# Layer 1's modulation products moved from the front into layer 0's attention, and another order of work where layer 0's experts end

## The chip, the cores and the metric

The kernel runs on one core of a Trainium2 chip. The metric is the device time of one execution in microseconds, as the median of several runs. The core has five engines that run side by side and wait for each other by semaphores: TensorE (PE) multiplies matrices, VectorE (DVE), ScalarE (ACT) and GpSimd (POOL) do elementwise work, and SyncE (SP) issues nearly all the transfers (DMA), on one queue.

## The reference

One step of a diffusion backbone with two layers, over 512 latent tokens (`x_sample`) and 128 context tokens (`x_prompt`), of width 1024. What matters here is that each layer scales, shifts and gates its activations by six rows per condition, and these rows depend on the conditioning vectors and the weights alone, not on the tokens:

```python
def adaln(cond, w, b):
    m = (jax.nn.silu(cond) @ w + b)[:, None, :]      # w: 1024 x 6144
    return jnp.split(m, 6, axis=-1)

def trunk(x, cond, P, caches):
    for layer in range(DEPTH):                        # DEPTH = 2
        sh1, sc1, g1, sh2, sc2, g2 = adaln(cond, P['ada_w'][layer], P['ada_b'][layer])
        xm = rms_norm(x, P['norm1_w'][layer]) * (1 + sc1) + sh1
        out = even_mixer(xm, ...) if layer % 2 == 0 else odd_mixer(xm, ...)
        x = x + g1 * out
        xm = rms_norm(x, P['norm2_w'][layer]) * (1 + sc2) + sh2
        x = x + g2 * ec_moe(xm, ...)                  # 16 experts, capacity 80 tokens each
    return rms_norm(x, P['final_norm_w'])
```

The even mixer (layer 0) is one input projection, an mLSTM and an attention over 8 heads; the odd mixer (layer 1) is another input projection, a latent attention and a gated scan. Both end in an output projection and a routed mixture of 16 experts of three 2 MB matrices each.

## The kernel before

The program is a chain of blocks, one for each stage, and every block ends in a barrier of all engines: `front` (modulation, norm, layer 0's input projection), `mlstm`, `attention("gqa")`, `out_and_route(0)`, `experts(0)`, `odd_front`, `attention("mla")`, `out_and_route(1)`, `experts(1)`, and the final norm. The two expert blocks stream 48 weight matrices each and take more than half the time.

**The modulation.** The two layers' 12 rows are cut in six chunks (layer, third of 2048 columns), and each chunk in KD = 8 pieces of 1 MB of `ada_w`. `piece_product` (line 171) is four matmuls of 512 columns for one piece, into one row of PSUM banks; when the eight pieces of a chunk are summed, `chunk_rows` (line 185) adds the bias on VectorE and `store_chunk` writes the rows to `mod_rows` in memory, whence later stages load them. Chunk 0 stands at the very start of `front`. The 40 pieces of chunks 1 to 5 go between the units of layer 0's input projection: `front` has 25 units (5 column cuts x 5 tiles of 128 tokens) of 24 matmuls (lines 421 to 423), and after each unit from the third on come two pieces, until none is left; three buffers of 1 MB hold the pieces (NMOD = 3). The trace counts a product as 8 records, two for each matmul.

**The attention.** `attention("gqa")` has 40 units: 8 heads x 5 token tiles, four of them wide (640 keys) and the fifth short (the 128 context tokens). TensorE's iteration i makes the scores of unit i (line 1241) and then the transposes of unit i - 4 (line 1210); from iteration 14 on it also makes a few products with the values (line 1223) of the pair of heads before, as STEPS says. Between scores and transposes one unit passes VectorE (row maximum, line 1266; reciprocal, 1275), ScalarE (exponential, 1310) and GpSimd, which multiplies by the reciprocal (line 1336) except for every fifth unit. VectorE copies the transposes out (line 1283). The SP queue of this block (`out_loads`, `issue`) issues the 4 MB of `ev_w_out` (line 1365), two broadcast rows of `mod_rows` into `hold` (1368), and five tiles of `x`, each when its place in memory has been freed by the scores:

```python
sp.dma_start(wv, w_out.rearrange("(k p) n -> p k n", p=P)).then_inc(s["w"], 16)
if l == 0:
    for cond in range(2):
        sp.dma_start(hold[:, cond, :], mod_rows[l, cond:cond + 1, 2 * D:3 * D].to_broadcast([P, D])).then_inc(s["gm"], 16)
for t in range(TILES):
    if l == 0:
        sp.wait_ge(scored, TILES * (((t + 1) * D - 1) // NT + 1))
```

**Where layer 0's experts end.** The last four expert matrices go to the slots LAST_SLOTS; SP then loads three cuts of layer 1's input weight `od_w_in` (`sync_last`), the token numbers (`ids`, line 1943) and the token rows. `scalar_last` (line 2372) rounds the first two cuts (w0, w1) to the high half of a two-part product; between them stand `result_high(0)` and `(1)` (line 2162), which round the last expert's result. VectorE and GpSimd make the low halves of w1 (`vector_after`, line 2391, and `gpsimd_last`). The block ends when all of this is done, and TensorE then begins `odd_front`.

## Time and profile before

| | |
|---|---|
| median of 3 runs | 1392.59 us (1391.61 to 1392.81) |
| the profiled execution: its own time, and its span | 1392.07 us, 1390.3 us |
| mean granted clock of TensorE | 0.981 |
| TensorE busy | 1289.3 us, 93% |
| VectorE, ScalarE, GpSimd busy | 48%, 35%, 20% |
| read from memory | 308 MB |

The profile is of one execution. A time such as "278.7" is counted from the start of its span; "idle before" is the time for which an engine waited ahead of an instruction, with what ended the wait. A granted clock of 1.00 is TensorE's level of 2.4 GHz, 0.50 that of 1.2 GHz.

### The profile page before, as it was taken

How to read it: one execution, taken by the hardware profiler on the slowest of the kernel's cores; microseconds unless marked ns; L12 is line 12 of the kernel's file. 1: busy time of each engine (PE TensorE's matmuls, PEld its weight loads, DVE VectorE, ACT ScalarE, POOL GpSimd, SP SyncE). 2: the span in 40 equal slices, each digit the busy share in tenths (PEclk: the TensorE clock that was granted, in tenths of full speed). 3: DMA queues.
4: the chain of work that ended last, by engine and by line, in shares of the span. 5: the costliest groups of instructions: out<-in, count | busy, mean ns of one | idle time of the engine just before them, and what ended most of it. 6: DMA issues, size and time to landing. Idle time of an engine off the chain costs nothing. (4 is left out here: it accounts for less than half of the span.)

```text
span 1390.3 us, 34498 instructions
## 1 busy us (share of the span) xinstructions
PE 1289.3 (93%) x14873; PEld 955.2 (69%) x14873; DVE 665.8 (48%) x1574; ACT 491.9 (35%) x1131; POOL 280.4 (20%) x239
## 2 busy tenths in 40 slices
PE   5999998879899999999989999989999999999996
PEld 1755566756687577777768999555578576777773
DVE  1535614677635243333345646956654433333336
ACT  2723213766423211111125468665533321111113
POOL 0000103596101011111110030645400201111101
PEclk7999999999999999999998999999999999999997
DMA  9688861041448999999982012050065999999985
GB/s 362 233 318 336 334 225 47 5 167 46 157 195 320 365 368 377 375 375 368 369 314 57 1 65 70 1 227 1 1 245 197 391 344 374 376 373 378 376 299 182
DMA packets 105827, 334.27 MB, mean 240 GB/s; under 512 B 23182, under 2 KB 29164, under 8 KB 99532
## 3 DMA queue, kind: packets, MB, share of 16 engines
q1 hardware_dynamic: 99276, 310.11, 59.0%
q0 software_dynamic: 5824, 19.86, 6.1%
q8 instruction: 117, 1.92, 0.6%
q10 hardware_dynamic: 576, 2.10, 0.4%
q14 instruction: 34, 0.28, 0.1%
HBM read 308.13 MB, written 23.89 MB: 239 GB/s over the span
## 5 line engine op out<-in xcount | busy, mean ns | idle before, releaser
L2053 PE MATMUL psum<-proj,wraw 128*64 128x80 f32 x7680 | 285.6, 234 | 14.8 <-issue 14.5
L2053 PEld LDWEIGHTS psum<-proj,wraw 128*64 128x64 f32 x7680 | 272.7, 137 | 32.1 <-issue 29.7
L2102 ACT ACTIVATE proj<-psum,proj 128x64 f32<-128x64 f32 x232 | 67.3, 395 | 289.8 <-PE psum L1981 289.8
L1993 PE MATMUL psum<-wraw,proj 128*32 128x512 f32 x1152 | 156.0, 596 | 2.2 <-ACT proj L2108 1.2
L1959 POOL DMA_INDIRECT x_rows<-modrow,idx x30 | 42.8, 1428 | 430.6 <-DVE modrow L2221 430.6
L2216 DVE SCALAR_TENSOR_TENSOR modrow<-psum,proj 64x512 f32<-64x512 f32 x60 | 44.9, 749 | 132.0 <-PE psum L1999 131.6
L1336 POOL TENSOR_SCALAR ring<-ring,small 128x640 f32<-128x640 f32 x48 | 90.2, 1883 | 40.3 <-DVE small L1275 39.9
L1999 PE MATMUL psum<-wraw,proj 128*16 128x256 f32 x1152 | 96.4, 379 | 1.4 <-issue 0.9
L2176 DVE TENSOR_SCALAR proj<-psum,proj 128x64 f32<-128x64 f32 x232 | 55.7, 317 | 85.4 <-PE psum L1981 85.4
L1999 PEld LDWEIGHTS psum<-wraw,proj 128*16 128x16 f32 x1152 | 35.5, 97 | 80.5 <-issue 73.6
L1266 DVE TENSOR_REDUCE small<-psum 128x1 f32<-128x640 f32 (+1 forms) x80 | 57.3, 716 | 53.8 <-PE psum L1241 53.4
L421 PE MATMUL psum<-ring_rounded,xT_rounded 128*128 128x512 f32 (+1 forms) x200 | 76.6, 383 | 3.2 <-DVE xr_rounded L638 3.2
L423 PE MATMUL psum<-ring_rounded,xr_rounded 128*128 128x512 f32 (+1 forms) x200 | 74.0, 370 | 0.0
L422 PE MATMUL psum<-ring_rounded,xT_rounded 128*128 128x512 f32 (+1 forms) x200 | 73.9, 370 | 0.0
L1665 PE MATMUL psum<-ring_rounded,proj_rounded 128*128 128x512 f32 x160 | 65.4, 409 | 1.8 <-DVE xT_rounded L1793 1.5
L2202 DVE TENSOR_TENSOR proj<-proj,psum 128x320 f32<-128x320 f32 x30 | 14.6, 488 | 108.2 <-ACT proj L2129 108.2
L1667 PE MATMUL psum<-ring_rounded,xT_rounded 128*128 128x512 f32 x160 | 63.5, 397 | 0.0
L1666 PE MATMUL psum<-ring_rounded,proj_rounded 128*128 128x512 f32 x160 | 62.8, 392 | 0.0
L1993 PEld LDWEIGHTS psum<-wraw,proj 128*32 128x32 f32 x1152 | 38.1, 110 | 35.7 <-issue 12.9
L1310 ACT ACTIVATE ring<-psum,small 128x640 f32<-128x640 f32 x64 | 50.8, 794 | 25.0 <-DVE small L1269 21.0
L2221 DVE SCALAR_TENSOR_TENSOR modrow<-psum,proj 16x256 f32<-16x256 f32 x120 | 57.7, 481 | 1.8
L1210 PE MATMUL psum<-ident,ring 128*128 128x128 f32 x320 | 46.9, 278 | 9.7 <-POOL ring L1336 7.0
(524 smaller groups left out, 2366.3 us busy)
## 6 DMA issues: line engine op xcount, KB each, us to landing
wraw<-in_exp_w_gate_dram SPq DMA_DIRECT2D x128, 512.0 KB
wraw<-in_exp_w_up_dram SPq DMA_DIRECT2D x128, 512.0 KB
wraw<-in_exp_w_down_dram SPq DMA_DIRECT2D x128, 512.0 KB
ring<-in_ada_w_dram SPq DMA_DIRECT2D x29, 1024.0 KB, 7.1
hold<-in_ada_w_dram SPq DMA_DIRECT2D x14, 1024.0 KB, 6.7
ring<-in_ev_w_in_dram SPq DMA_DIRECT2D x4, 2048.0 KB, 12.5
xr<-x_rows SPq DMA_DIRECT2D x15, 512.0 KB, 6.6
proj<-in_ada_w_dram SPq DMA_DIRECT2D x5, 1024.0 KB, 8.3
```

The lines of the kernel that those rows point to most:

```text
L421: pe.matmul(bank(n % UB, w), xTh[:, k, tok], mv[:, k, :], start=(k == 0), stop=False)
L422: pe.matmul(bank(n % UB, w), xTh[:, k, tok], mv_low[:, k, :], start=False, stop=False)
L423: mm = pe.matmul(bank(n % UB, w), xTl[:, t, k, :], mv[:, k, :], start=False, stop=(k == KD - 1))
L1336: pool.tensor_scalar(Pb[u % NB][:, 0:w], Pb[u % NB][:, 0:w], rr[:, u % NB:u % NB + 1], None, ALU.mult).then_inc(s["n"], 1)
L1665: pe.matmul(bank(u % 4), xh[:, t % 2, k, :], wv_high[:, k, cut], start=first, stop=False)
L1666: pe.matmul(bank(u % 4), xh[:, t % 2, k, :], wv_low[:, k, cut], start=False, stop=False)
L1667: return pe.matmul(bank(u % 4), x_low, wv_high[:, k, cut], start=False, stop=last)
L1993: mm = pe.matmul(psum[quad(q, 32), b, :], xs[:, quad(q % 2, 32)], pair[q // 2], start=first, stop=last)
L1999: mm = pe.matmul(psum[quad(q, CAPP), b, 0:QP], xs[:, CAPS:CAP], pair[q // 2][:, q % 2 * QP:(q % 2 + 1) * QP], start=first, stop=last)
L2053: mm = pe.matmul(psum[c:c + WT, b, f * CAP:(f + 1) * CAP], wraw[SLOT_OF[m]][:, at:at + WT], rows, start=(k == 0 and f == 0), stop=(k == KD ...
L2102: ins = act.activation(xgT[:, e % 2, k, lo:hi], bank(0)[:, k * CAP + lo:k * CAP + hi], ACT.Identity, scale=scale_of[:, c, k:k + 1], bias=s ...
L2221: return dve.scalar_tensor_tensor(out=y[CAPS:CAP, q * QP:(q + 1) * QP], in0=psum[rows, down_banks(e)[1], 0:QP], scalar=gd[rows, 1, e:e + 1 ...
```

## The change

Five things change. The pieces of layer 1's chunks (3 to 5, 24 of the 40) leave `front` and go to `attention("gqa")`, where `next_modulation` loads and multiplies them; in `front` one piece, not two, follows each of the units 3 to 18, and the loads of the weight cuts keep their places among the units. In the attention the products use PSUM bank 7, so the values of a pair of heads now share bank 6 and the context's values go to bank 5. The clearing of semaphores (with its barrier) moves from ahead of the attention to behind it. In the last slots of the experts, `up` of expert 15 and `down` of expert 14 change places, and the wait for the token numbers is one matrix shorter. And ScalarE rounds w0 ahead of w1, with the two `result_high` between the pieces of w1; VectorE and GpSimd swap their pieces of w1's low halves. Numbers of lines in the diff are those of the program before and after.

```diff
 front():
-            pieces = [(c, k) for c in range(1, len(CHUNKS)) for k in range(KD)]
+            pieces = [(c, k) for c in range(1, 3) for k in range(KD)]
-                for _ in range(2):
-                    if left and n >= 3:
-                        plan.append(("piece", left.pop(0)))
-            plan += [("piece", p) for p in left]
+                if left:
+                    plan.append(("piece", left.pop(0)))
-                        if p in (9, 19, 29):
-                            weight(2 + p // 10)
+                        if p in (4, 9, 14):
+                            weight(2 + p // 5)
 attention():
-            STEPS = ((0,), (1,), (2,), (3,), (4, 5), (6,), (7,), (8,), (9, 10), ())
+            STEPS = ((0,), (1,), (2,), (3,), (4, 5), (6,), (7,), (8,), (9,), ())
...
+                        if "tensor" in extra:
+                            extra["tensor"](pe, i)
...
+                        if "vector_rows" in extra:
+                            extra["vector_rows"](dve, own, i)
+        def next_modulation():
+            s = {n: sem("m1_" + n) for n in ("in0", "in1", "in2", "used", "rows", "bias", "stored")}
+            pieces = [(c, k) for c in range(3, len(CHUNKS)) for k in range(KD)]
+            buf = [spare[:, 0:2048], spare[:, 2048:4096], holdf]
+            unit_of = {5 + 3 * p // 2: p for p in range(len(pieces))}
+            def load(sp, p):
+                c, k = pieces[p]
+                if p == 0:
+                    load_bias(sp, 3, s["bias"])
+                    load_bias(sp, 4, s["bias"])
+                if p == 11:
+                    sp.wait_ge(s["rows"], 1)
+                    store_chunk(sp, 3, s["stored"])
...
+                if p >= 3:
+                    sp.wait_ge(s["used"], p - 2)
+                sp.dma_start(buf[p % 3], piece_source(c, k)).then_inc(s[f"in{p % 3}"], 16)
...
+            def tensor(pe, i):
+                if i not in unit_of:
+                    return
+                p = unit_of[i]
+                c, k = pieces[p]
+                pe.wait_ge(s[f"in{p % 3}"], 16 * (p // 3 + 1))
+                if k == 0 and c > 3:
+                    pe.wait_ge(s["rows"], c - 3)
+                piece_product(pe, c, k, buf[p % 3], (7, 7)).then_inc(s["used"], 1)
+            def vector_rows(dve, own, i):
+                p = unit_of.get(i - 1)
+                if p is None or p % KD < KD - 1:
+                    return
+                c = pieces[p][0]
+                dve.wait_ge(s["used"], p + 1)
+                dve.wait_ge(s["bias"], 16 * GRP * max(2, c - 2))
+                chunk_rows(dve, own, c, (7, 7))
+                dve.sem_inc(s["rows"], 1)
 out_loads():
+            BEFORE_ROWS = (8, 14, 17, 23, 24)
+                if ahead:
+                    for p in range(3):
+                        ahead["load"](sp, p)
                 sp.dma_start(wv, w_out.rearrange("(k p) n -> p k n", p=P)).then_inc(s["w"], 16)
-                if l == 0:
-                    for cond in range(2):
-                        sp.dma_start(hold[:, cond, :], ...)
                 for t in range(TILES):
                     if l == 0:
+                        for p in range(BEFORE_ROWS[t - 1] if t else 3, BEFORE_ROWS[t]):
+                            ahead["load"](sp, p)
                         sp.wait_ge(scored, TILES * (((t + 1) * D - 1) // NT + 1))
...
+                if ahead:
+                    ahead["finish"](sp)
+                for cond in range(2):
+                    sp.dma_start(hold[:, cond, :], ...)
 experts():
-        LAST_SLOTS = (2, 3, 7, 8)
+        LAST_SLOTS = (2, 7, 3, 8)
-                sp.wait_ge(s["mm"], M - 1)
+                sp.wait_ge(s["mm"], PLACE_OF[1, NE - 1] + 1)
 scalar_last():
-                for i, free in ((1, 40), (0, 38)):
+                for i, free in ((0, 38), (1, 40)):
...
-                    for (a, b), high in odd_w[i][1]:
+                    for n, ((a, b), high) in enumerate(odd_w[i][1]):
                         act.activation(high, odd_w[i][0][:, a:b, :], ACT.Copy).then_inc(s["whigh"], 1)
-                    if i == 1:
-                        result_high(0)
-                        result_high(1)
+                        if i == 1 and n in (1, 2):
+                            result_high(n - 1)
 vector_after():
-                for n, ((a, b), high) in enumerate(highs[0:2]):
+                for n in (2, 3):
...
 the chain of blocks:
         mlstm()
-        clear_semaphores()
...
         attention("gqa", ...)
+        clear_semaphores(list(early.values()))
```

On the SP queue, these are the rows of the attention block before, from its start: the 4 MB output weight, the two rows of `mod_rows`, and the token tiles.

```order
L1365 DMA ring<-in_ev_w_out_dram 128x8x1024
L1368 DMA hold<-mod_rows 128x1024 x2
L1376 DMA xr<-in_x_sample_dram 128x1024 [waits f0_modT] x4
L1376 DMA xr<-in_x_prompt_dram 128x1024 [waits f0_modT]
```

And these are the first rows of the same block after the change.

```order
L180 DMA modrow<-in_ada_b_dram 2x512 x8
L1394 DMA extra<-in_ada_w_dram 128x2048 x2
L1394 DMA hold<-in_ada_w_dram 128x2048
L1432 DMA ring<-in_ev_w_out_dram 128x8x1024
L1394 DMA extra<-in_ada_w_dram 128x2048 [waits m1_used] x2
L1394 DMA hold<-in_ada_w_dram 128x2048 [waits m1_used]
L1394 DMA extra<-in_ada_w_dram 128x2048 [waits m1_used] x2
L1442 DMA xr<-in_x_sample_dram 128x1024 [waits gqa_p]
```

Eight bias rows and three pieces now stand ahead of the output weight, and the pieces 3 to 7 behind it, ahead of the first token tile.

On TensorE, these are the rows of the attention's iterations 9 and 10 before: scores (line 1241) and transposes (line 1210).

```order
L1241 MATMUL psum<-ring_rounded,xr_rounded 128x256 [waits f0_modT]
L1241 MATMUL psum<-ring_rounded,xr_rounded 128x256
L1210 MATMUL psum<-ident,ring 128x128 [waits f0_xhigh,f0_tmpa,f0_recip]
L1210 MATMUL psum<-ident,ring 128x128 x4
L1241 MATMUL psum<-ring_rounded,xr_rounded 128x320 [waits f0_modT]
L1241 MATMUL psum<-ring_rounded,xr_rounded 128x320 x3
L1210 MATMUL psum<-ident,ring 128x128 [waits f0_xhigh,f0_tmpa,f0_recip]
L1210 MATMUL psum<-ident,ring 128x128 x4
```

After the change the same two iterations read so (scores are line 1246, transposes 1214).

```order
L1246 MATMUL psum<-ring_rounded,xr_rounded 128x256 [waits gqa_p]
L1246 MATMUL psum<-ring_rounded,xr_rounded 128x256
L1214 MATMUL psum<-ident,ring 128x128 [waits gqa_c1,gqa_c0,gqa_n]
L1214 MATMUL psum<-ident,ring 128x128 x4
L171 MATMUL psum<-extra,small 2x512 [waits m1_in0]
L171 MATMUL psum<-extra,small 2x512 x3
L1246 MATMUL psum<-ring_rounded,xr_rounded 128x320 [waits gqa_p]
L1246 MATMUL psum<-ring_rounded,xr_rounded 128x320 x3
L1214 MATMUL psum<-ident,ring 128x128 [waits gqa_c1,gqa_c0,gqa_n]
L1214 MATMUL psum<-ident,ring 128x128 x4
```

The product of piece 3 stands between them, with a wait for that piece's transfer; pieces 0, 1 and 2 stand behind iterations 5, 6 and 8.

## Rows read from the trace of the kernel before

**Rows 1.** The page: busy time, share of the span and instructions by engine.

```profile
PE 1289.3 (93%) x14873; PEld 955.2 (69%) x14873; DVE 665.8 (48%) x1574; ACT 491.9 (35%) x1131; POOL 280.4 (20%) x239
```

**Rows 2.** Front, 59 to 216 us: modulation products grouped; busy, mean ns, idle before.

```profile
L171 PE MATMUL psum<-ring,small 128*2 128x512 f32 x216 | 27.2, 592 | 2.3 <-DMA ring<-in_ada_w_dram 2.3
L171 PE MATMUL psum<-hold,small 128*2 128x512 f32 x104 | 13.7, 592 | 3.7 <-DMA hold<-in_ada_w_dram 3.7
```

**Rows 3.** Front timeline, TensorE: start, length, line, count, [idle before].

```profile
204.79 1.90 PE L171 MATMUL psum<-ring,small 128*2 128x512 f32 x16
206.62 0.50 PE L421 MATMUL psum<-ring_rounded,xT_rounded 128*128 128x512 f32 x1
...
213.98 1.04 PE L171 MATMUL psum<-hold,small 128*2 128x512 f32 x8
214.84 1.04 PE L171 MATMUL psum<-ring,small 128*2 128x512 f32 x8
```

**Rows 4.** Attention timeline, TensorE, after unit 9, and one steady iteration.

```profile
293.07 0.83 PE L1241 MATMUL psum<-ring_rounded,xr_rounded 128*128 128x320 f32 x4
...
305.98 0.85 PE L1241 MATMUL psum<-ring_rounded,xr_rounded 128*128 128x320 f32 x4
306.67 0.71 PE L1210 MATMUL psum<-ident,ring 128*128 128x128 f32 x5
307.31 0.65 PE L1223 MATMUL psum<-proj 128*64 128x256 f32 x4
307.89 0.86 PE L1241 MATMUL psum<-ring_rounded,xr_rounded 128*128 128x320 f32 x4
```

**Rows 5.** Attention windows: span, busy by engine, clock, DMA share, GB/s.

```profile
278.60:302.50 23.90, 17.21 (x105) 13.06 (x105) 18.85 (x55) 17.06 (x41) 22.36 (x16) 1.00 0.63 243
302.50:306.00 3.50, 3.50 (x16) 2.39 (x14) 1.70 (x5) 1.91 (x5) 3.13 (x4) 0.52 0.00 0
```

**Rows 6.** Attention after 306 us, TensorE's transposes grouped.

```profile
L1210 PE MATMUL psum<-ident,ring 128*128 128x128 f32 x110 | 15.8, 274 | 2.5 <-POOL ring L1336 2.1
```

**Rows 7.** Attention timeline, the SP queue's issues.

```profile
278.69 0.40 SPq L1365 DMA_DIRECT2D ring<-in_ev_w_out_dram  x1
279.14 1.05 SPq L1368 DMA_DIRECT2D hold<-mod_rows  x2
```

**Rows 8.** The bias loads (line 180): issue, ns min/median/max.

```profile
L180 SPq DMA_DIRECT2D modrow<-in_ada_b_dram x20: 248/262/351, 32.1 to 162.5; - x20
```

**Rows 9.** The two hold loads (line 1368): issue to landing.

```profile
DMA to landing us min/median/max: 13.7/14.1/14.4
```

**Rows 10.** Attention windows of 2 us, DMA in the last two columns.

```profile
283.00:285.00 2.00, 0.91 (x8) 0.65 (x7) 1.53 (x7) 1.41 (x3) 2.00 (x2) 1.00 1.01 416
293.00:295.00 2.00, 1.49 (x13) 1.23 (x11) 1.58 (x4) 1.45 (x4) 2.00 (x2) 1.00 0.13 45
```

**Rows 11.** The modulation's row additions on VectorE (line 185).

```profile
L185 DVE TENSOR_TENSOR modrow<-psum,modrow x20: 667/686/697, 93.7 to 218.1; 2x512 f32<-2x512 f32 x20
```

**Rows 12.** Turn to layer 1: ScalarE and VectorE timeline.

```profile
718.72 3.26 ACT L2372 ACTIVATE ring_rounded<-ring 128x832 fp32r<-128x832 f32 x4 [9.71 <-DMA ring<-in_od_w_in_dram]
...
727.20 0.63 ACT L2162 ACTIVATE ring_rounded<-ring 80x512 fp32r<-80x512 f32 x1 [1.19 <-DVE ring L2216]
727.74 3.88 ACT L2372 ACTIVATE ring_rounded<-ring 128x1024 fp32r<-128x1024 f32 x4
728.47 1.95 DVE L2391 TENSOR_TENSOR ring_rounded<-ring,ring_rounded 128x832 fp32r<-128x832 f32 x2
```

**Rows 13.** Turn to layer 1: SP issues, and TensorE's first product.

```profile
682.41 13.17 SPq L1410 DMA_DIRECT2D wraw<-in_exp_w_down_dram  x8
731.92 0.76 PE L1893 MATMUL psum<-ring_rounded 80*128 80x512 f32 x1 [5.67 <-PEq L1623]
```

**Rows 14.** After the turn, in windows: the granted clock.

```profile
732.00:736.00 4.00, 4.00 (x10) 3.13 (x11) 1.44 (x2) 2.04 (x3) 3.25 (x5) 0.50 0.10 24
740.00:744.00 4.00, 4.00 (x22) 3.61 (x22) 1.42 (x5) 2.64 (x6) 0.00 (x0) 0.65 0.45 136
```

More of the change, by code:

```diff
@@ L113, in sem, with clear_semaphores @@
             return in_use[-1]
-        def clear_semaphores():
-            nc.clear_and_free_semaphores(in_use)
-            in_use.clear()
+        def clear_semaphores(keep=()):
+            nc.clear_and_free_semaphores([x for x in in_use if x not in keep])
+            in_use[:] = keep
             nc.all_engine_barrier()
@@ L1208, in turn @@
                             pe.wait_ge(s["c1"], wides(u))
+                        pair, step = divmod(u - 2 * TILES, 2 * TILES)
+                        if step == 0 and pair >= 1:
+                            pe.wait_ge(s["out"], 2 * pair)
+                        if step == 2 * TILES - 1 and pair >= 0:
+                            values(pair, TILES, 0)
                         for j in range(TILES if wide[u] else 1):
@@ L1222, in values @@
                             if j < TILES:
-                                pe.matmul(psum[64 * r:64 * r + 64, 6 + c, 0:256], v_of(h, 0, j), slots[h % NSL][:, j, part], start=(j == 0), stop=(j == TILES - 1))
+                                pe.matmul(psum[64 * r:64 * r + 64, 6, part], v_of(h, 0, j), slots[h % NSL][:, j, part], start=(j == 0 and c == 0), stop=(j == TILES - 1),
+                                          skip_group_check=True)
                             else:
-                                mm = pe.matmul(psum[64 * r:64 * r + 64, 7, 256:256 + P], v_of(h, PT, 0), ctxT[:, h % 4, :], start=True, stop=True)
+                                mm = pe.matmul(psum[64 * r:64 * r + 64, 5, 256:256 + P], v_of(h, PT, 0), ctxT[:, h % 4, :], start=True, stop=True)
                         if j == TILES:
@@ L1376, in issue @@
                     sp.dma_start(xr[:, t, :], src).then_inc(s["x"], 16)
-                if l:
-                    for cond in range(2):
-                        sp.dma_start(hold[:, cond, :], mod_rows[l, cond:cond + 1, 2 * D:3 * D].to_broadcast([P, D])).then_inc(s["gm"], 16)
+                if ahead:
+                    ahead["finish"](sp)
+                for cond in range(2):
+                    sp.dma_start(hold[:, cond, :], mod_rows[l, cond:cond + 1, 2 * D:3 * D].to_broadcast([P, D])).then_inc(s["gm"], 16)
             return issue
@@ L3051, in build @@
         early = {n: sem("e0_" + n) for n in ("w", "gm", "x", "high", "low")}
+        ahead = next_modulation()
         tmp = Carve(ringf, ML_AT)
@@ L3054, in build @@
         attention("gqa", BH, BD ** -0.5, lambda h, t: q_pair[:, h, t * P:(t + 1) * P],
-                  even_keys, even_values, slots, Carve(ringf, 5 * 4096), extra={"sync": out_loads(0, A["ev_w_out"][0], early), "gpsimd": later_queries, **out_splits(0, early)}, short=P)
+                  even_keys, even_values, slots, Carve(ringf, 5 * 4096), extra={"sync": out_loads(0, A["ev_w_out"][0], early, ahead), "gpsimd": later_queries, "tensor": ahead["tensor"],
+                                             "vector_rows": ahead["vector_rows"], **out_splits(0, early)}, short=P)
+        clear_semaphores(list(early.values()))
         ready = expert_semaphores(0)
```

32 lines of the change are left out of this document (22 added, 10 removed).

## The prediction

> **What bounds the kernel now.** I read the page first: TensorE is busy for 93% of the span [rows 1], so a change is worth what it takes from TensorE's row of work or puts into its gaps. Then I read the three stages that the change touches, each by its own rows.
>
> In the front the groups by line come first. The modulation's products are 216 + 104 records there, all of them in TensorE's row of work, and the idle time ahead of them, 2.3 + 3.7 = 6.0 us, ended with the landing of a piece [rows 2]. The timeline shows the price of a product: from a pair's start to the next unit's first matmul 206.62 - 204.79 = 1.83 us, and of two single ones the first takes 214.84 - 213.98 = 0.86 us [rows 3]; so a product that is followed by a matmul of the unit costs 1.83 - 0.86 = 0.97 us.
>
> In the attention two phases are to be told apart. From iteration 15 on TensorE sets the pace: one iteration lasts 307.89 - 305.98 = 1.91 us without a gap, of which scores take 0.69, transposes 0.64 and values 0.58 us [rows 4]. Before that TensorE has no values to multiply and is busy for 17.21 of 23.9 us, while GpSimd, which normalises, is busy for 22.36 [rows 5]. So the early iterations have room on TensorE, and none on GpSimd. After 306 us what is left of such room is 2.1 us of waits for GpSimd ahead of transposes [rows 6].
>
> Where layer 0's experts end, TensorE stands idle for 5.67 us ahead of layer 1's first product, at 731.92 [rows 13]. The last to end are ScalarE's four pieces of w0, 727.74 + 3.88 = 731.62 [rows 12].
>
> **The front.** 24 products leave. In 16 units a pair becomes a single one, which saves 0.86 us each, 13.8 us; four units lose their pair of 1.83 us, 7.3 us. The 6.0 us of waits for pieces go too, since half the pieces at the same number of units leave the queue with one megabyte for each unit, and a unit with its product takes 5 to 7 us (the one from 206.62 to 213.98, with transposes behind it, 7.4 us [rows 3]). Sum **-27.1 us**; at least -21.1, if other transfers take the place of the waits.
>
> **The attention up to iteration 15.** Eight bias rows are issued first, 8 x 0.262 = 2.1 us [rows 8], then pieces 0 to 2, then the 4.19 MB of the output weight, then piece 3. The trace shows that the queue serves in order: the two `hold` loads were issued directly behind the output weight, at 279.14 us and half a microsecond later [rows 7], and landed 13.7 and 14.4 us after it [rows 9], that is when the DMA engines, at 416 GB/s, ran dry in the window from 293 us [rows 10]. Those were 5.24 MB in the 15.4 us from 278.69 to 294.1, or 12.6 us at the full rate and 2.8 us of start and end. Piece 3 has 3 x 1.05 + 4.19 MB ahead of it and ends at 8.39 MB, 20.2 us at that rate. I add 2.1 for the bias rows and 2.4 of start and end (the issues overlap), and get 24.7 us after the block's start.
>
> TensorE wants piece 3 after iteration 9. Before, that iteration ended at 293.07 - 278.69 = 14.4 us [rows 4, 7]; products 0 to 2 add between 0 (they fit in the gaps) and 2.9 us; I take 16.0. So TensorE waits about 8.7 us, from 7.4 to 10.3. Behind the waiting product stand all later scores, so ScalarE, VectorE and GpSimd run dry as well. From then on TensorE has what it needs: pieces 4 and 5 were issued with piece 3 and land every 2.5 us, and they are wanted at 3.6 and 5.9 us behind it. The work left to the end of iteration 15 is products 3 to 7, 5 x 0.97 = 4.9 us, and iterations 10 to 15 at the full clock: four of 1.33 and two of 1.91, less 0.85 for a short unit's scores and transposes, 8.3 us. That ends at 24.7 + 13.2 = 37.9 us, where before it was 305.98 - 278.69 = 27.3. Sum **+10.6 us**.
>
> A wait this long also costs clock. After 5.67 us of idle TensorE [rows 13] the granted clock was 0.50 from 732 us and 0.65 in the window to 744 [rows 14]; in the attention itself there was a stretch of 3.5 us at 0.52 [rows 5]. The loss is between 0.48 x 3.5 = 1.7 us and 0.5 x 8 + 0.35 x 4 = 5.4 us. As the iterations behind the wait leave no gaps, I take **+2.2 us**.
>
> **The attention after it.** Products 8 to 23 lie on a TensorE that is full: 16 x 0.97 = **+15.5 us**; the two waits for GpSimd go under them, **-2.1 us** [rows 6]. For each chunk VectorE adds the bias, 4 x 0.686 = 2.7 us [rows 11], and products 8 and 16 wait for it. VectorE comes to it at about the end of an iteration, and TensorE arrives one iteration, 1.91 us, later: about 1.1 us of wait each, and some 2 us behind the last chunk, where TensorE has only transposes and values left. I take **+4.2 us**, with 0 and 3 x 2.7 = 8.2 as bounds. The token tiles and the `hold` rows are now issued later, but only the stage after the barrier reads them, behind its whole output projection; nothing for it. Without that cover the `hold` rows would cost what such a transfer takes on an empty queue, by the numbers above 2.8 + 1.05 MB / 416 GB/s, about 5 us. Clearing the semaphores only changes its place: nothing. The values in bank 6 are the same matmuls: nothing, though without bank 7's half they wait for VectorE's copy at a pair's first transposes, under the same 2.1 us.
>
> **The turn to layer 1.** ScalarE, which waited until 718.72 for w1 (w0 is issued ahead of it), can round w0 and two pieces of w1 from then on (3.88 + 1.6 us), that is, before the first `result_high`. Behind the second, 727.20 + 0.63 [rows 12], one piece of 0.8 us is left, and ScalarE ends at 728.7 in place of 731.62. Then VectorE, free at 728.47 [rows 12], ends last with two subtractions of 0.98 us, at 730.4: -1.2 us. Against it `up` of expert 15 is issued only when an earlier matrix is done, where before SP stopped at that point for the `down` behind it, at 682.41 [rows 13]; if the queue has run dry by then, token numbers and w1 come up to 1.5 us later. I take **-0.8 us**, from -2 to +1.
>
> **The sum.** -27.1 + 10.6 + 2.2 + 15.5 - 2.1 + 4.2 - 0.8 = +2.5 us. The profiled execution took 1392.07 us, its span 1390.3; that gives 1394.6, and as the median of the runs stands 0.5 us above the profiled one, I forecast **1395 us**, with a range of its own from 1391 to 1399. The change takes waits and products from the front and hands nearly all of it back in the attention, most of that in one wait for one piece.
>
> By the Trainium skill, "DMA: Bandwidth & Descriptors", section "Specifications", one core's share of the memory's bandwidth is about 358 GB/s. This case's trace differs: 416 GB/s [rows 10], and the measurement decides. By the page's rate piece 3 would land about 3 us later, and the time would be near 1398 us.
>
> **Rivals.** *Faster: piece 3 is not held up.* If transfers behind the output weight pass it, or it flows faster, TensorE never waits in iteration 9; then the early part is set by GpSimd and costs only about the two products of iterations 14 and 15, +2 in place of 10.6 + 2.2, and the time is about 1384 us. For it speaks that the gaps are there [rows 5]; against it, the landing of the `hold` loads behind the same weight [rows 9]. It decides if the wait is under 4 us. Chance 0.27.
>
> *Slower: the clock stays down.* If the half clock that follows the wait of iteration 9 lasts as long as behind the turn to layer 1 [rows 14], it costs 5.4 in place of 2.2 us: 1398 us. It ends slower as soon as the half clock costs 0.4 us more than I take. Against it: the iterations after the wait are denser than those after 732 us. Chance 0.16. The Trainium skill, "TensorE: Matmul & The Clock Gate", section "HAM oscillation — how this bites in real kernels", holds against changes like this one: matmuls that wait for a transfer in a loop find the clock at half rate after each wait. The fall of the clock after 5.67 us of idle time [rows 13, 14] agrees.
>
> *Slower: VectorE's row additions stand bare.* All three chunks cost their whole 2.7 us on TensorE: +4.0 us, 1399 us. Chance 0.10.
>
> *The front doesn't give what it should.* The waits of 6.0 us come back as waits for weight cuts or for VectorE: 1401 us. Chance 0.05.
>
> **How the numbers follow.** The forecast has 0.42. A measurement of this kernel tells a difference from none at about 0.2%, 2.8 us, so from 1389.8 to 1395.4 is the same; the forecast lies just inside it, and I give 0.30 of its 0.42 to the same and 0.12 to slower. With the three slower rivals that makes slower 0.43, same 0.30, and faster 0.27. The range is 1384 to 1402: half of the faster rival lies below, and little above.
>
> **What would show it.** In the changed trace: the mLSTM should begin about 27 us earlier, with no wait for a piece in the front behind the first chunk. In the attention TensorE should stand still for 7 to 10 us ahead of the product of piece 3, released by a transfer, with a granted clock near 0.5 behind it; that wait missing is the faster rival. Products 8 and 16 should wait about 1 us for VectorE, and the whole attention block should be about 30 us longer. The idle time ahead of layer 1's first product should fall by about 1 us, and ScalarE should no longer be the last there. I am wrong if the wait is elsewhere, above all if the output weight doesn't block the queue, or if the early iterations don't absorb products 0 to 2.

## The result, and the profile after

The changed kernel takes 1403.41 us in the median of its runs (1402.54 to 1408.25), the kernel before 1392.1 us beside it: 1.0072 times as long, with a 95% interval from 1.0040 to 1.0104. Timed once more in later rounds it was 1406.64 against 1394.97 us, 1.0100 (1.0075 to 1.0125). The forecast was 1395 us and its range ended at 1402. The change makes the kernel slower, by 11 to 12 us, where 2.5 us were expected. (Both kernels scatter from run to run, the kernel before from 1389 to 1403 us; part of this goes with the granted clock, as is shown below.)

The profiled execution of the changed kernel took 1402.74 us, its span is 1400.9 us, 10.6 more than before. This is where the two spans part; the last column adds up, over windows of 1 us, TensorE's busy time times what the granted clock lacks to 1.00. Below, microseconds of half clock mean this loss.

| stage | before | after | difference | of it half clock |
|---|---|---|---|---|
| front and mLSTM | 278.7 | 249.6 | -29.1 | -1.3 |
| attention of layer 0 | 83.5 | 120.2 | +36.7 | +4.6 |
| from its end to the output projection | 3.6 | 5.1 | +1.5 | 0 |
| output projection, experts, turn to layer 1 | 366.1 | 366.3 | +0.3 | +1.7 |
| layer 1 up to its attention | 182.6 | 182.3 | -0.3 | -1.1 |
| attention of layer 1 | 93.6 | 94.8 | +1.2 | 0 |
| the rest | 382.2 | 382.6 | +0.4 | +0.1 |

The changed attention has 6.3 us of half clock, where before it was 1.7: 1.5 us from 255 to 258, ahead of the wait for piece 3, which cost nothing, since in every window from 254 to 276 us the DMA engines moved 377 to 442 GB/s and the wait ended with the piece; 2.0 us behind that wait; and 2.8 us at the block's end. A second profiled execution of the changed kernel gives 120.1 us for this block, with 6.2 us of half clock in it.

The front gave what it should. The groups by line that answer to [rows 2], from the first to the last unit, show the products left there and no idle time ahead of them:

```profile
L171 PE MATMUL psum<-ring,small 128*2 128x512 f32 x88 | 11.5, 592 | 0.0
L171 PE MATMUL psum<-hold,small 128*2 128x512 f32 x40 | 5.4, 592 | 0.0
```

The attention gave back more than that. The six longest waits of TensorE in this block (who waited, for whom: us in total, times, longest):

```profile
PE psum L171 <- DMA extra<-in_ada_w_dram: 8.0, 1, 8.0
PE psum L171 <- DVEq L1420: 3.0, 2, 1.5
PE psum L1246 <- ACT ring L1319: 2.5, 2, 1.4
PE psum L1214 <- DVE ring L1290: 2.1, 1, 2.1
PE psum L1227 <- DVE xT L1268: 1.3, 1, 1.3
PE psum L1214 <- issue: 1.1, 1, 1.1
```

The first row is the wait that the prediction named: once, 8.0 us, for a piece's transfer. The second is the wait of products 8 and 16 for VectorE, 1.5 us each. No row names GpSimd any more, which had the most before:

```profile
PE psum L1210 <- POOL ring L1336: 4.7, 6, 1.1
```

In the timeline of TensorE (start, length, line, [idle before]) the same waits have their places. These rows answer to [rows 4]; scores are now line 1246, transposes 1214, values 1227:

```profile
249.60 1.41 PE L1246 MATMUL psum<-ring_rounded,xr_rounded 128*128 128x320 f32 x8 [0.30 <-PEq L868]
...
265.88 0.50 PE L1246 MATMUL psum<-ring_rounded,xr_rounded 128*128 128x256 f32 x2
274.91 1.89 PE L171 MATMUL psum<-extra,small 128*2 128x512 f32 x8 [7.98 <-DMA extra<-in_ada_w_dram]
...
290.22 1.04 PE L171 MATMUL psum<-extra,small 128*2 128x512 f32 x8
...
296.58 1.04 PE L171 MATMUL psum<-hold,small 128*2 128x512 f32 x8 [1.50 <-DVEq L1420]
...
359.02 0.74 PE L1214 MATMUL psum<-ident,ring 128*128 128x128 f32 x5 [2.13 <-DVE ring L1290]
...
364.30 5.28 PE L1227 MATMUL psum<-ring,proj 128*64 128x256 f32 x32
```

The scores of iteration 9 start at 265.88, and the product of piece 3 stands still until 274.91, 25.4 us after the block's start (the prediction said 24.7). The product of piece 7 begins at 290.22 and takes 0.97, so it ends 41.6 us after the start, where before that place was reached at 27.3. The wait at 359.02 is the one behind the last chunk, and the values at the end (364.30) take 5.28 us.

The SP queue's rows answer to [rows 7] and show the order that makes the first wait: eight bias rows, three pieces, the weight, and piece 3 when product 0 has freed its buffer.

```profile
249.55 2.35 SPq L180 DMA_DIRECT2D modrow<-in_ada_b_dram  x8
251.94 0.83 SPq L1394 DMA_DIRECT2D extra<-in_ada_w_dram  x2
252.81 0.43 SPq L1394 DMA_DIRECT2D hold<-in_ada_w_dram  x1
253.28 0.66 SPq L1432 DMA_DIRECT2D ring<-in_ev_w_out_dram  x1
259.95 2.63 SPq L1394 DMA_DIRECT2D extra<-in_ada_w_dram  x2
```

Piece 3 was issued at 259.95 or just behind it and used at 274.91, 15 us later: it was ready to go and stood behind the weight. This agrees with the Trainium skill, "DMA: Bandwidth & Descriptors", section "Queues, rings and completion order": each DMA engine takes the descriptors of a queue in the order of its ring.

And three windows show the granted clock (the column ahead of the last two), as in [rows 5, 14]:

```profile
275.00:280.00 5.00, 4.84 (x23) 2.86 (x19) 1.77 (x5) 0.85 (x2) 0.60 (x1) 0.61 1.01 418
362.00:366.00 4.00, 3.43 (x16) 2.19 (x18) 3.92 (x5) 1.01 (x2) 0.00 (x0) 0.50 0.59 217
402.00:404.00 2.00, 2.00 (x5) 1.58 (x6) 0.97 (x3) 1.34 (x4) 0.00 (x0) 0.50 0.00 0
```

Behind the wait for piece 3 the clock stands at 0.61; behind the waits at the block's end at 0.50, which the prediction did not have; and at 402 us it falls to 0.50 for some 3 us although TensorE was busy without a gap from 395 us on. The second profiled execution has such a stretch at the same place (400 to 404 us). Before, one stood from 302.5 to 306 us [rows 5], there behind iterations with gaps. Such a stretch costs about 1.7 us, and there are more or fewer of them in each execution. Over the runs of the kernel before, the span falls by 0.7 to 0.95 us for each 0.001 of mean clock, and that accounts for a third to three fifths of the scatter; the rest is open.

At the turn to layer 1, these rows answer to [rows 12, 13]. First VectorE's instruction that waits for the token numbers, before and after; then ScalarE, VectorE and TensorE after the change.

```profile
722.05 1.51 DVE L2263 TENSOR_SCALAR ring_rounded<-ring 80x640 fp32r<-80x640 f32 x1 [3.92 <-DMA ring<-in_token_ids_dram]
```

```profile
732.04 1.99 DVE L2330 TENSOR_SCALAR ring_rounded<-ring 80x640 fp32r<-80x640 f32 x1 [4.46 <-DMA ring<-in_token_ids_dram]
738.19 0.88 ACT L2439 ACTIVATE ring_rounded<-ring 128x832 fp32r<-128x832 f32 x1
738.93 1.95 DVE L2458 TENSOR_TENSOR ring_rounded<-ring,ring_rounded 128x832 fp32r<-128x832 f32 x2
728.72 6.96 PE L143 MATMUL psum<-ident 128*128 128x128 f32 x60
741.18 0.76 PE L1960 MATMUL psum<-ring_rounded 80*128 80x512 f32 x1 [5.49 <-PEq L1690]
```

ScalarE ends at 739.07, VectorE 1.8 us later at 740.88, so ScalarE is indeed no longer the last. But layer 1's first product comes 741.18 - 728.72 = 12.46 us after the last expert product, and before it was 731.92 - 719.29 = 12.63: 0.2 us gained in this pair of traces, not 0.8. The token numbers landed 0.6 us later against the last expert product than before (732.04 - 728.72 = 3.3 us behind it, before 722.05 - 719.29 = 2.8). One pair says little here, though: over all profiled executions of this case the same distance is 10.99, 12.63 and 12.70 us with the old order, and 11.16 to 12.46 us with the new one, in the median of twelve 11.17.

In layer 1's attention, one row of TensorE's waits shows what the banks change. Before and after:

```profile
PE psum L1210 <- POOL ring L1336: 2.2, 2, 1.1
```

```profile
PE psum L1214 <- DVE xT L1268: 2.9, 2, 1.5
```

The transposes at the start of a pair waited for GpSimd before; now they wait longer, for VectorE's copy of the values out of the shared bank. The row grew by 0.7 us, the whole block by 1.2.

### The profile page after: what moved, and what is told of

It is laid out like the page before. It is cut to its first block and busy times, and to the rows that moved or that the text cites. A ratio compares the mean times of both kernels' runs of the same rounds, so it can differ in the third digit from the quotient of the medians.

```text
span 1400.9 us, 34504 instructions
## 1 busy us (share of the span) xinstructions
PE 1298.0 (93%) x14873; PEld 957.5 (68%) x14873; DVE 666.3 (48%) x1574; ACT 491.9 (35%) x1131; POOL 280.5 (20%) x239
```

## The experiments

All are timed beside the kernel before. With the scatter of the clock, the ratios are good to 0.2 to 0.4%, so the stage that an edit touches is read from the trace as well. The theory is that of the prediction: one wait for a transfer, its half clock, and VectorE's additions.

**The output weight behind piece 7.**

```diff
-                sp.dma_start(wv, w_out...)                # ahead of piece 3
+                if l:
+                    sp.dma_start(wv, w_out...)            # layer 1 as before
                 for t in range(TILES):
                     if l == 0:
                         for p in range(BEFORE_ROWS[t - 1] if t else 3, BEFORE_ROWS[t]):
                             ahead["load"](sp, p)
+                        if t == 0:
+                            sp.dma_start(wv, w_out...)    # behind piece 7
```

> The changed kernel with one edit: the 4 MB output weight is issued behind piece 7, not ahead of piece 3. If the 8.0 us wait ahead of the product of piece 3 and the half clock behind it (about 2 us) are what the attention lost beyond the products' own price, the wait goes, piece 8 waits 0 to 2 us instead, and the time falls by 8 to 10 us to 1393 to 1395. The rival, that the early iterations have no room for products and the wait only stands where GpSimd would have set the pace anyway, gives a fall of under 3 us, to 1400 or more.

1405.09 against 1393.21 us, 1.0082 (1.0054 to 1.0109): no better than the changed kernel. The wait hasn't gone, it has moved. The same view of waits:

```profile
PE psum L171 <- DMA hold<-in_ada_w_dram: 6.8, 1, 6.8
```

It now stands ahead of piece 8. The attention took 117.6 us in place of 120.2. The expectation was wrong in that the whole weight of 4 MB costs about the same at either place among pieces that TensorE uses up one after another: the two pieces in reserve cover less than its 10 us (an estimate, 4.19 MB at 416 GB/s). It does not speak for the rival, as the quarters below show.

**TensorE kept busy during the wait**, with 72 and with 34 added matmuls on an idle bank.

```diff
+                if p == 3:
+                    keep_busy(pe, 72, 6)                  # and, in the second run, 34
                 pe.wait_ge(s[f"in{p % 3}"], 16 * (p // 3 + 1))
```

> The changed kernel with 72 added matmuls of 128 columns into an idle bank ahead of the wait for piece 3, about 8 us at the full clock, so that TensorE waits as long but does not stand idle. If the idle time is what halves the clock, the granted clock from 275 to 280 us reads 1.00 in place of 0.61 and the time falls by about 2 us, to 1401. If the clock falls for another reason, it reads 0.6 again and the time stays at 1403 or rises.

The 72 matmuls took 16.2 us, twice what I had reckoned, so the wait was overdone: the attention took 129.4 us in place of 120.2, and the time was 1408.71, 1.0103 (1.0067 to 1.0140). The clock read 1.00 from 266 to 291 us.

> The changed kernel with 34 added matmuls ahead of the wait for piece 3, 7.7 us at the 0.226 us that each took in the run with 72, so that they fill the wait and no more. If the idle time costs clock beyond the wait itself, the stretch from product 3 to the end of product 7 takes 14.8 us in place of 16.3, the runs' mean clock rises above the changed kernel's 0.972, and the time falls by 2 to 5 us, to 1400 to 1404. If the clock's stretches come anyway, mean clock and time stay.

Here the filling fits. The timeline's rows of the added matmuls and of product 3, and the window that read 0.61:

```profile
268.53 7.76 PE L143 MATMUL psum<-ident 128*128 128x128 f32 x68
276.60 1.04 PE L171 MATMUL psum<-extra,small 128*2 128x512 f32 x8 [0.31 <-DMA extra<-in_ada_w_dram]
275.00:280.00 5.00, 4.24 (x33) 2.93 (x31) 1.50 (x5) 0.87 (x2) 0.34 (x1) 1.00 1.00 397
```

The clock stays at 1.00, and product 3 to the end of product 7 take 14.85 us (276.60 to 291.45) in place of 16.28. The time is 1403.14, 1.0074 (1.0048 to 1.0101), beside 1.0100 of the changed kernel, and the mean clock over the runs is 0.978 in place of 0.972 (0.981 and 0.980 for the kernel before beside them). The idle time of 8 us therefore costs about 1.4 us of clock behind it, that much is shown in the trace. What it saves in the whole is not shown: the attention took 119.9 us against 120.2, because piece 3 landed 1.2 us later in this execution (26.6 us after the block's start), and of the 3.5 us between the two means of the runs' spans (1401.3 and 1404.8) the kernel before differs by 2.1 itself between those rounds.

**The weight in quarters, and the first pieces ahead of the block.** Two ways to take the wait away without moving it, each by its main lines:

```diff
                             ahead["load"](sp, p)
+                            if p in (6, 8, 10, 12):
+                                quarter(sp, p // 2 - 3)   # 1 MB of w_out
...
```

> The changed kernel with the output weight cut into four loads of 1 MB, issued behind pieces 6, 8, 10 and 12. If the wait comes from 4 MB in one stretch ahead of a piece (8.0 us ahead of piece 3 in the changed kernel, 6.8 us ahead of piece 8 with the weight behind piece 7), no wait for a piece is longer than 2 us, and the attention takes about 112 us in place of 120, the whole 1394 to 1396. If the queue has no room for the weight among the pieces at all, the waits spread over pieces 7 to 14 and add up to 6 us or more, and the time stays above 1400.

```diff
 mlstm(), block.sync:
+                    for p in range(NEARLY):               # NEARLY = 3
+                        ahead["load"](sp, p)
                     sp.wait_ge(s["carry"], len(sums))
 out_loads():
-                    for p in range(3):
+                    for p in range(NEARLY, 3):
...
```

> The changed kernel with pieces 0 to 2 and their bias rows issued in the mLSTM block, where the DMA engines are nearly idle, so that the output weight is first in the attention's queue. Piece 3 should land about 16 us after the block's start in place of 25.4, and TensorE should wait for it 0 to 2 us: the attention 110 to 112 us, the whole 1393 to 1395. If the early iterations can't take the products without GpSimd falling behind, TensorE's wait for the transfer turns into waits ahead of transposes and the block stays above 115.

The quarters: 1397.09 against 1392.45, 1.0025 (1.0004 to 1.0045). The pieces in the mLSTM block: 1396.19, 1.0022 (0.9998 to 1.0046). In both the wait for a transfer is gone from the list, and the attention takes 109.5 and 110.4 us, as short as expected or shorter, while both times are 1 us above the expected ranges. The three longest waits of the first of them, and its product 7:

```profile
PE psum L171 <- DVEq L1420: 3.0, 2, 1.5
PE psum L1246 <- ACT ring L1319: 2.5, 2, 1.4
PE psum L1214 <- DVE ring L1290: 2.1, 1, 2.1
280.99 1.04 PE L171 MATMUL psum<-extra,small 128*2 128x512 f32 x8
```

What is left are mainly VectorE's waits. Behind the last of them the clock did not fall in this execution, as the window of the block's end shows:

```profile
347.50:358.00 10.50, 6.93 (x60) 4.77 (x58) 7.13 (x12) 3.22 (x4) 0.00 (x0) 1.00 0.32 103
```

And the SP rows of the second show why it works: bias rows and pieces go out at 202 us, and the weight is first in the attention's queue.

```profile
202.41 2.37 SPq L180 DMA_DIRECT2D modrow<-in_ada_b_dram  x8
204.82 0.83 SPq L1396 DMA_DIRECT2D extra<-in_ada_w_dram  x2
205.69 0.43 SPq L1396 DMA_DIRECT2D hold<-in_ada_w_dram  x1
...
248.46 0.40 SPq L1434 DMA_DIRECT2D ring<-in_ev_w_out_dram  x1
258.86 2.63 SPq L1396 DMA_DIRECT2D extra<-in_ada_w_dram  x2
```

So the wait was the greatest single loss: 10 us of the attention. But without it product 7 ends at 281.96, 33.6 us after the block's start, where before that place was reached at 27.3: eight products of 0.97, 7.8 us, cost 6.3. In the second run it is 32.3, a cost of 5.0. The two differ by the half clock in these iterations, 3.1 and 1.4 us (before 1.7); without it, both come to about 5 us. The early iterations have room for some 3 us of the 7.8, no more.

**Products spaced.** Two free iterations behind each chunk and an earlier end:

```diff
-            unit_of = {5 + 3 * p // 2: p for p in range(len(pieces))}
+            unit_of = {i: p for p, i in enumerate((5, 6, 8, 9, 11, 12, 13, 14, 17, 18, 19, 21, 22, 23, 24, 25, 28, 29, 30, 31, 32, 33, 34, 35))}
-            BEFORE_ROWS = (8, 14, 17, 23, 24)
+            BEFORE_ROWS = (8, 15, 19, 24, 24)
```

> The changed kernel with another table of iterations for the products: two free iterations behind each chunk's last product, and the last product behind iteration 35 in place of 39. The wait ahead of piece 3 stays. If the waits for VectorE's row additions (1.5 us each ahead of products 8 and 16, 2.1 us in the tail) and the half clock at the block's end (2.8 us) are a loss of their own, the attention takes 5 to 8 us less, 112 to 115 us. If VectorE only hands the same time on as other waits, it stays above 118.

> Pieces 0 to 2 issued in the mLSTM block and the spaced table of iterations together. If both losses are separate, the attention takes 103 to 106 us, and the whole 1386 to 1389, faster than before; if they share a cause, the sum of the two gains is not reached by 3 us or more.

Alone 1407.7, 1.0084 (1.0053 to 1.0114), with an attention of 123.4 us; with the pieces in the mLSTM block 1400.26, 1.0029 (1.0008 to 1.0050), 115.8 us. My theory of the second loss fell, and the other expectation held: VectorE hands the time on. Of the 3.2 us that the table alone cost in the attention, 2.4 are half clock (8.7 us in place of 6.3), so it is mainly the missing gain that speaks. The two longest waits of that run, VectorE's additions, and TensorE's next transposes:

```profile
PE psum L171 <- DMA extra<-in_ada_w_dram: 7.5, 1, 7.5
PE psum L1214 <- issue: 7.3, 3, 2.6
290.44 2.83 DVE L185 TENSOR_TENSOR modrow<-psum,modrow 2x512 f32<-2x512 f32 x4
295.40 0.74 PE L1214 MATMUL psum<-ident,ring 128*128 128x128 f32 x5 [2.64 <-issue]
```

The products no longer wait, but the transposes do, three times and 7.3 us in all, more than the 5.1 us of before. The profile names nobody for these waits ("issue"); that they are for VectorE is read from the times. While VectorE adds rows for 2.8 us, from 290.44 to 293.27, it copies no transposes; its next copy of them starts at 294.74, and TensorE's next transposes at 295.40.

**The additions in one instruction.** The table is the old one again; layer 1's attention has its old banks back, in a run of its own first, with the pieces in the mLSTM block:

```diff
-            STEPS = ((0,), (1,), (2,), (3,), (4, 5), (6,), (7,), (8,), (9,), ())
+            one = name == "gqa"
+            STEPS = ((0,), (1,), (2,), (3,), (4, 5), (6,), (7,), (8,), (9,) if one else (9, 10), ())
...
-                        dve.tensor_copy(xT[:, pair, 0:NS], bank(6)).then_inc(s["out"], 1)
-                        dve.tensor_copy(xT[:, pair, NS:NT], psum[:, 5, 256:256 + P]).then_inc(s["out"], 1)
+                        if one:
...
+                        else:
+                            dve.tensor_copy(xT[:, pair, 0:256], psum[:, 6, 0:256]).then_inc(s["out"], 1)
+                            dve.tensor_copy(xT[:, pair, 256:NT], psum[:, 7, 0:NT - 256]).then_inc(s["out"], 1)
```

> The kernel with pieces 0 to 2 in the mLSTM block, and layer 1's attention back in its old bank layout (it has no products to make room for). If the new layout costs layer 1 about 1.2 us in waits for VectorE's copy, its attention takes 93.6 us of net time again in place of 94.7, and the time falls by 1 us, to 1395; if the layout is innocent, both stay.

1395.73, 1.0006 (0.9985 to 1.0028): not to be told from the run without it by time. Layer 1's attention can be compared where it has no half clock in it: 93.6 us before, 94.8 in the changed kernel and in that with the quarters, and with the old banks 93.4 in the run that follows. So the 1.2 us of the banks are there. Then

```diff
-                chunk_rows(dve, own, c, (7, 7))
+                q = slice(0, 32 * (GRP - 1) + 2)
+                own(dve.tensor_tensor(modrow[q, c % 2, :], psum[q, 7, :], modrow[q, c % 2, :], ALU.add))
+                own.wait()
```

(the bias rows go out with piece 3, and `modrow` is cleared in the mLSTM block).

> The same kernel, and in the attention each chunk's bias is added in one VectorE instruction over 98 partitions in place of four over 2. If VectorE's 2.75 us per chunk is what TensorE waits for, in whatever place (5.2 us in the changed kernel, 7.3 us with the spaced table), the waits ahead of products 8 and 16 and in the tail fall below 0.5 us each, and the attention takes 4 to 5 us less, about 105 us, the whole 1390 or 1391, faster than before. If they stand for something else, they stay.

**1387.65 against 1394.97 us, 0.9951 (0.9932 to 0.9971): faster than both kernels.** The attention took 104.4 us; in the run before this one, from which it differs by this edit and what goes with it, it took 111.3, so the gain is 6.9 us where 4 to 5 were expected. All the waits of its attention, and the new instruction:

```profile
PE psum L1250 <- ACT ring L1327: 2.5, 2, 1.4
PE psum L1231 <- DVE xT L1273: 1.3, 1, 1.3
PE psum L1218 <- DVE proj L1298: 1.1, 2, 0.6
PE psum L1218 <- issue: 1.1, 1, 1.1
PE psum L1218 <- DVE xT L1273: 0.5, 2, 0.3
PE psum L1250 <- PEq L868: 0.4, 1, 0.4
284.25 0.68 DVE L1428 TENSOR_TENSOR modrow<-psum,modrow 98x512 f32<-98x512 f32 x1
```

One instruction over 98 partitions takes 0.68 us, as long as one over 2 had [rows 11]; the Trainium skill, "VectorE: DVE Perf Modes", section "Why tensor_reduce can't reduce along partition axis", says that each of the 128 lanes is a pipeline of its own and the data streams along the free dimension, and the trace agrees. Products 8 and 16 and the transposes behind the last chunk wait no more, and the half clock at the block's end is gone with them. In seven of the eight traces that have the 2.1 us wait there, the clock fell to half behind it, for 2.7 to 4.4 us of loss; only with the quarters it did not. No trace without this wait has it there. The block stands so in the windows, beside the changed kernel's:

```profile
248.33:352.69 104.36, 97.42 (x680) 54.73 (x680) 63.02 (x172) 53.17 (x124) 58.96 (x40) 0.97 0.79 289
```

```profile
249.60:369.80 120.20, 100.64 (x680) 56.38 (x680) 69.29 (x181) 53.06 (x124) 58.95 (x40) 0.93 0.74 277
```

TensorE's idle time fell from 20 to 7 us. The attention is 20.9 us longer than before, for products of 23.3 us.

**The banks alone and the turn alone**, each put into the kernel before.

```diff
+                        if step == 0 and pair >= 1:
+                            pe.wait_ge(s["out"], 2 * pair)
+                        if step == 2 * TILES - 1 and pair >= 0:
+                            values(pair, TILES, 0)
...
-                        dve.tensor_copy(xT[:, pair, 0:256], psum[:, 6, 0:256]).then_inc(s["out"], 1)
-                        dve.tensor_copy(xT[:, pair, 256:NT], psum[:, 7, 0:NT - 256]).then_inc(s["out"], 1)
+                        dve.tensor_copy(xT[:, pair, 0:NS], bank(6)).then_inc(s["out"], 1)
+                        dve.tensor_copy(xT[:, pair, NS:NT], psum[:, 5, 256:256 + P]).then_inc(s["out"], 1)
```

> The kernel before with the attention's new bank layout alone: both column halves of the values in one bank, the context's values in another, no modulation moved. If the new wait for VectorE's copy at a pair's first transposes costs what the trace of the changed kernel shows in layer 1 (1.0 us over three pairs), both attentions together cost 1 to 2 us: 1393 to 1394. The prediction's price was nothing: 1392.

1398.8 against 1393.21, 1.0045 (1.0023 to 1.0067). This is more than I can account for. The waits that the layout makes are there, as this row of layer 1 shows:

```profile
PE psum L1215 <- DVE xT L1267: 2.9, 2, 1.5
```

In layer 0 the same row reads 2.9 us too, and the block's length at the full clock rises by 1.5 us (81.8 to 83.3). With the 1.2 us of layer 1 that is under 3 us. The mean clock of the runs, 0.9775 against 0.9803, would stand for 2 to 3 us more by the scatter above, and so for most of the rest of the 5.6 us. The profiled execution has 8 us of half clock in layer 1's attention alone, where before there is none; but the new layout isn't needed for that, as two runs with the old banks there had 6.5 and 6.7 us, and two of those with the new ones none. Whether the layout brings on more of these stretches, or these runs had more of them by chance, is not settled.

```diff
-        LAST_SLOTS = (2, 3, 7, 8)
+        LAST_SLOTS = (2, 7, 3, 8)
-                sp.wait_ge(s["mm"], M - 1)
+                sp.wait_ge(s["mm"], PLACE_OF[1, NE - 1] + 1)
-                for i, free in ((1, 40), (0, 38)):
+                for i, free in ((0, 38), (1, 40)):
...
```

> The kernel before with the new order at the end of layer 0's experts alone. By the prediction's term it gains 0.8 us (1391.3); by the trace of the changed kernel, where layer 1's first product came 12.46 us after the last expert product in place of 12.63, it gains 0.2 us and is not to be told from no change; a rival is that the later transfers cost more than the order gains, 1393 or more.

The same edit taken back in the fastest kernel:

> The fastest kernel so far (pieces 0 to 2 in the mLSTM block, layer 1's old bank layout, each chunk's bias in one instruction) with the order at the end of layer 0's experts as it was before the change. If the new order gains what the prediction gave it, this is 0.8 us slower, 1388.5; if it gains nothing, the two are not to be told apart; if it costs, this is faster, 1386 or 1387.

The turn alone: 1395.83 against 1393.21, 1.0008 (0.9985 to 1.0031). The fastest kernel without it: 1387.35, 0.9956 (0.9939 to 0.9974), against 0.9951 with it. Neither a gain nor a cost of the turn shows in the times, which would not show one of less than 3 us or so. In the traces, layer 1's first product comes 11.44 us after the last expert product with the turn alone, where before it was 12.63, and in the fastest kernel 11.17 us with the turn and 12.70 without it. That speaks for a gain of 1.2 to 1.5 us; but the kernel before with the new banks, which has the old order, shows 10.99 us in an execution in which the token numbers landed 1.4 us behind that product (before 2.8), so the gain isn't settled.

**The changed kernel again.**

> The changed kernel itself, timed again in the same rounds as the two others and with the granted clock of every run. If half-clock stretches are a part of its loss, its mean clock lies below that of the kernel before, and the runs' spans fall with a higher clock; if the loss is all waits and products, the mean clocks are equal and the time is 10 us longer at the same clock.

Its runs had a mean clock of 0.972 and a mean span of 1404.8 us, those of the kernel before 0.980 and 1392.8. With 0.7 to 0.95 us for each 0.001, the 0.008 of clock would stand for 6 to 8 of the 12 us, and waits and products for the rest. That is an estimate from how the runs scatter, not shown stretch by stretch, and it is too high: the mean also counts the half clock within the wait for piece 3, where TensorE had nothing to do (about 0.001). In the profiled execution the half clock makes up 4.0 of 10.6 us.

## Why the prediction went wrong

The forecast added up to +2.5 us, and the profiled execution showed +10.6. Of the 8.1 us between them, 4.7 lie in the attention after iteration 15, 1.5 in the attention before it, 1.7 in the clock in the output projection and 1.2 in layer 1's banks; the other terms came out 1.0 us better together.

*The front, -27.1 us:* right. 29.1 us less, of which 1.5 are the barrier that moved and are paid back behind the attention, so -27.6; 1.3 of it is less half clock.

*The wait for piece 3, 8.7 us:* right in place and cause: 8.0 us ahead of the product of piece 3, released by its transfer, with the weight ahead of it in the queue. That it can be taken away by order alone was shown twice. The size agrees in part by luck: the piece landed 0.7 us later than reckoned, and TensorE came to it 17.4 us after the block's start, not 16.0, as products 0 to 2 were not absorbed (3.0 us later than before, 1.5 of them half clock).

*The attention up to iteration 15, +10.6 and +2.2 us:* measured +14.3 us. The wait's end was 0.7 us late, and products 3 to 7 with their iterations took 16.3 us in place of 15.4, 1.1 of them in a wait ahead of transposes that I had not priced.

*The attention after iteration 15, +15.5 - 2.1 + 4.2 = +17.6 us:* this is the step that failed; measured +22.3. The products cost their 0.97 us, the waits for GpSimd went under them. The term for VectorE's additions, 4.2 us, was too small, and nothing was put down for the clock behind them: they cost 1.5 + 1.5 + 2.1 = 5.1 us of waits, and behind the last of these the values went at half speed, 2.8 us more (360 to 368 us). That is 7.9 us in place of 4.2, close to the bound of 8.2 that the prediction gave, and the size of the slower rival in which the additions stand bare, though not by its way. Making the additions short took 6.9 us from the block, which shows the cause. The remaining 1 us is half in waits for VectorE's copy of the values (0.5, the shared bank), and half open. The one other table that was tried showed no place free of the additions, as VectorE's own work waits behind them.

*The clock, "As the iterations behind the wait leave no gaps, I take +2.2 us":* right for the one place that it priced. Behind the wait for piece 3 the clock cost 1.4 us by the run with the wait filled, 2.0 by the windows. But no other place was priced, neither the block's end, +2.8 us, nor the output projection, where the profiled execution lost 1.7 us more. The slower rival with 1398 us had the right sign and the wrong place.

*The values in shared banks, nothing:* wrong, and it reaches a stage that I hadn't looked at: layer 1's attention shares the code. 1.2 us there, by the block's length at the full clock; possibly more by the clock.

*The turn, -0.8 us:* not settled. The one pair of traces shows 0.2 us, the times nothing, and most of the other traces about 1 us or more.

*The faster rival, 1384 us without the wait:* the wait could be taken away, and the time was 1396 or 1397, not 1384. Its price for eight early products, 2 us, was too low: they cost 5.0 and 6.3. I had read GpSimd's 22.36 busy us of 23.9 [rows 5] as room on TensorE, but a product stands in TensorE's row of work ahead of the scores that GpSimd's next unit is waiting for, so most of it lengthens the same chain. This reading is argued, not tested; what agrees with it is that GpSimd, up to product 7 of the run with the quarters, waited 7.5 us for VectorE's reciprocals, where before it waited 1.2.

## What to carry to other kernels

Work moved into a stage with idle time is free only if it doesn't stand ahead of what the stage's slowest chain waits for; price it in full until a trace shows otherwise. Ask of each transfer that is added what lies ahead of it in its queue, and of each added wait what the clock does behind it, at every such wait and not only at the longest. And before work is spread out to hide a helper's share, make that share short: one VectorE instruction in place of four gained 6.9 us in the attention, and the new place that was tried for the products gained nothing.

## What the runs showed of the hardware that I had not expected

The granted clock fell to half for about 3 us, 1.7 us of loss, in a stretch with TensorE busy without a gap (402 to 405 us in the changed kernel, and at 400 to 404 in its second profile), as well as behind idle time. The runs of one and the same kernel scatter by 14 us (1389 to 1403), with mean clocks from 0.975 to 0.987, so that an effect of 0.2% takes many runs or a reading stage by stage. And a matmul of 128 x 128 in f32, the filling, took 0.226 us, in two records of 0.113 each.
